# All adaLN modulation parts as TensorE products in four column groups, with eight weight slots loaded beside the first layer

**Profile.** How to read it: one execution, slowest core, us unless ns; L and a number is a source line. 1 busy time by engine, 2 the same in 40 slices (tenths; PEclk the granted TensorE clock), 3 DMA queues, 4 the chain that set the end, 5 groups by cost and what they waited for, 6 DMA issues and landing times.

```text
span 2472.7 us, 38175 instructions
## 1 busy us (share of the span) xinstructions
PE 2280.1 (92%) x11829; PEld 1690.6 (68%) x11829; DVE 1736.1 (70%) x3977; ACT 865.8 (35%) x1684; POOL 1162.8 (47%) x673
## 2 busy tenths in 40 slices
PE   6797998999877989999989889989999999999998
PEld 3686998999865433344459479989999964444443
DVE  7996798888654666666748856898887344455555
ACT  3354445666543100000043354656666520000002
POOL 1623587777774212222219535777777941111110
PEclk9898999999999999999999999989999999999999
DMA  7423357999999999999943023568999999999994
GB/s 305 166 94 119 111 180 261 366 370 366 388 406 403 368 402 401 404 401 408 409 136 117 9 69 111 156 218 323 367 369 365 396 380 381 408 401 403 409 402 183
DMA packets 182214, 737.64 MB, mean 298 GB/s; under 512 B 20448, under 2 KB 21600, under 8 KB 146656
## 3 DMA queue, kind: packets, MB, share of 16 engines
q1 hardware_dynamic: 116160, 394.42, 43.2%
q0 software_dynamic: 36864, 268.45, 27.6%
q10 hardware_dynamic: 29088, 73.54, 7.5%
HBM read 684.30 MB, written 52.04 MB: 298 GB/s over the span
## 4 chain that ended last, share of the span: by engine, by line
PE 58%; DVE 16%; DMA 15%; issue 5%; POOL 4%; ACT 2%; DVEq 0%; SPq 0%; ACTq 0%; POOLq 0%
PE ps L1836 27%; DMA raw<-in_v 9%; PE ps L1602 7%; PE ps L1603 7%; PE ps L1604 7%; PE ps L1821 5%; POOL w_lo L618 3%; DVE ga L1116 2%; DVE ps L1317 2%; DMA work<-in_uv,picked 1%; DVE ps L1398 1%; DVE work L1400 1%; PE ps L1774 1%; DMA w_lo<-g_dram 1%; DMA hots<-in_uv,picked 1%
## 5 line engine op out<-in xcount | busy, mean ns | idle before, releaser
L618 POOL TENSOR_TENSOR w_lo<-raw,w_hi 128x1024 fp32r<-128x1024 f32 x330 | 797.2, 2421 | 498.7 <-ACT w_hi L744 497.4
L1836 PE MATMUL ps<-raw,work 128*128 128x512 f32 x2048 | 900.4, 601 | 43.4 <-DMA raw<-in_v 38.5
L1602 PE MATMUL ps<-h_hi,w_hi 128*128 128x256 f32 (+1 forms) x2560 | 773.5, 302 | 36.4 <-POOL w_lo L618 35.9
L1836 PEld LDWEIGHTS ps<-raw,work 128*128 128x128 f32 x2048 | 390.6, 192 | 552.0 <-issue 517.7
L1603 PE MATMUL ps<-h_lo,w_hi 128*128 128x256 f32 (+1 forms) x2560 | 753.7, 294 | 0.0
L1604 PE MATMUL ps<-h_hi,w_lo 128*128 128x256 f32 (+1 forms) x2560 | 753.5, 294 | 0.0
L1602 PEld LDWEIGHTS ps<-h_hi,w_hi 128*128 128x128 f32 x2560 | 491.7, 192 | 49.1 <-POOL w_lo L618 45.6
L1603 PEld LDWEIGHTS ps<-h_lo,w_hi 128*128 128x128 f32 x2560 | 492.3, 192 | 0.0
L1604 PEld LDWEIGHTS ps<-h_hi,w_lo 128*128 128x128 f32 x2560 | 491.3, 192 | 0.0
L744 ACT ACTIVATE w_hi<-raw 128x1024 fp32r<-128x1024 f32 x330 | 347.4, 1055 | 88.7 <-DMA raw<-in_u 34.6
L998 ACT ACTIVATE ga<-ga (+1 forms) x256 | 53.0, 207 | 802.7 <-DVE hf L1459 220.2
(11 more groups left out here) (203 smaller groups left out, 2528.7 us busy)
## 6 DMA issues: line engine op xcount, KB each, us to landing
raw<-in_u SPq DMA_DIRECT2D x256, 512.0 KB, 5.3
raw<-in_v SPq DMA_DIRECT2D x256, 512.0 KB, 8.2
work<-in_mod_w SPq DMA_DIRECT2D x56, 512.0 KB, 10.2
a_dram<-ga ACTq DMA_DIRECT2D x96, 256.0 KB, 7.2
g_dram<-work ACTq DMA_DIRECT2D x16, 1536.0 KB, 9.3
work<-a_dram ACTq DMA_DIRECT2D x88, 256.0 KB, 8.5
hots<-in_mod_w SPq DMA_DIRECT2D x32, 512.0 KB, 3.7
raw<-in_wq SPq DMA_DIRECT2D x32, 512.0 KB, 3.5
```

The source lines that it names most:

```text
L618: nc.gpsimd.tensor_tensor(w_lo[:, m % RING, :], raw[:, m % RING, :], w_hi[:, m % RING, :].bitcast(F32), ALU.subtract).then_inc(lo_ready, 1)
L1602: mm(out, w_hi[:, s, cols], h_hi[:, k, first:], start=n == 0, stop=False)
L1836: last = mm(ps[:, Y_DENSE[NT - ND_TILES + t] + half, :], weights[:, t * P:(t + 1) * P], raw[:, s, half * 512:(half + 1) * 512], start=firs ...
```

**Old kernel.**

| what | value |
|---|---|
| median of 3 runs | 2467.99 us |
| profiled execution: own time, span | 2474.46 us, 2472.7 us |
| mean granted TensorE clock | 0.968 |
| PE, DVE, ACT, POOL busy | 92%, 70%, 35%, 47% of the span |
| chain that ended last | PE 58%, DVE 16%, DMA 15%, issue 5%, POOL 4%, ACT 2% |
| DMA | 737.64 MB, mean 298 GB/s |

**Computes.**

```python
def adaln(cvec, w, b):
    m = jax.nn.silu(cvec) @ w + b
    return jnp.split(m[:, None, :], 6, axis=-1)

for l in range(DEPTH):
    mp = adaln(c_ctx[None, :], mod_w[l], mod_b[l])      # context tokens
    ms = adaln(c, mod_w[l], mod_b[l])                   # latent tokens
    hp, hs = modulate(rms_norm(xp, g), mp[0], mp[1]), modulate(rms_norm(xs, g), ms[0], ms[1])
    op, os_ = attention_and_pool(hp, hs) if l == 0 else conformer_conv(hp, hs)
    xp, xs = xp + mp[2] * op, xs + ms[2] * os_
    hp, hs = modulate(rms_norm(xp, g2), mp[3], mp[4]), modulate(rms_norm(xs, g2), ms[3], ms[4])
    xp, xs = xp + mp[5] * peer(hp, ...), xs + ms[5] * peer(hs, ...)   # 16384 experts, top 16 of 8 heads
```

**Patch.** The 88 sums on VectorE go. All parts are products on TensorE, four k-blocks at a time: each of four 32-column groups of the array takes one k-block, with the silu'd conditioning columns as stationary operand (32 columns, two of them filled, their place shifted by the part) and the `mod_w` rows as moving operand of 2 x 512 columns. Eight such products are a "quad" of 2 MB. The two PSUM banks gather up to four parts; a copy by ScalarE to SBUF and eight small products (`fold_mods`) sum the four groups and turn the rows to columns, and VectorE adds the bias. All 96 blocks are loaded by the end of "wq" of layer 0, through eight slots: two quads and part 0 before the first projection, six quads beside "in", six beside "out", eight beside "wq". In the "v" sweep no modulation is loaded or summed. The first 2 x 512 KB of "in" weights come after the first sixteen blocks, and the transposition of the context rows (`h_rows`) stands behind the first 32 "u" blocks.

```diff
+MOD_GROUPS = ((0, 1), (2, 3, 4), (5, 6, 7), (8, 9, 10, 11))
+MOD_SLOTS = 8
+SLANT = 2 * (max(len(g) for g in MOD_GROUPS) - 1)
+MOD_BANK = 6
...
+            def mod_quad(m):                                        # SyncE
+
+                if m >= 2:
+                    sp.wait_ge(mod_used, m - 1)
+                for n in range(4 * m, 4 * m + 4):
+                    sp.dma_start(mod_slot(n), one(io["mod_w"], KC + n)).then_inc(mod_raw[n % MOD_SLOTS], 16)
...
-            conditioning()
-            for k in range(KC):
-                if k % 4 == 3:
-                    load("in", k // 4, k // 4)
-                sp.dma_start(shift_w[k], one(io["shift_w"], k)).then_inc(shift_loaded[k], 16)
-                mod_load(k)
-            load("in", 2, 2)
-            load("in", 3, 3)
+            for half in range(2):
+                for k in range(4 * half, 4 * half + 4):
+                    sp.dma_start(shift_w[k], one(io["mod_w"], k)).then_inc(shift_loaded[k], 16)
+                mod_quad(half)
+            for m in range(RING):
+                load("in", m, m)
...
             for m in range(RING, 10):
-                for _ in range(2):
-                    mod_load(n)
-                    n += 1
+                mod_quad(m - 2)
                 stream("in", m, 1, 1)
...
+            mod_quad(8)
+            mod_quad(9)
             for m in range(RING):
                 stream("out", RING + m, 1, 1)
-                mod_load(n + m)
+                mod_quad(10 + m)
...
+                    for m in range(RING, HS):
+                        stream("wq0", m, 1, 1)
+                        if m % 2:
+                            mod_quad(14 + m // 2)
...
-                    if layer == 0 and j >= 8 and j % 2:
-                        mods_of(0, j)
...
-                    late_mod(MSLOTS + k)                            # VectorE, beside "out"
-                    if k == KC - 1:
-                        dve.wait_ge(mod_ready, MOD_EARLY // MSLOTS)
-                        mod_scales([1])
                     residual("out", k)
...
-                    if layer == 0 and j >= 8:                       # VectorE, "v" sweep
...
-                        late_mods(0, j)
...
+            def four_rows(weights, k0, q, first, final=False):      # TensorE
+
+                for half in range(2):
+                    for g in range(4):
+                        last = mm(ps[32 * g:32 * (g + 1), MOD_BANK + half, :],
+                                  cvec[:, k0 + g, SLANT - 2 * q:SLANT - 2 * q + 32],
+                                  weights[g][:, half * 512:(half + 1) * 512], start=first, stop=final)
+                return last
+
+            def mod_quad(m):
+
+                for g in range(4):
+                    pe.wait_ge(mod_raw[(4 * m + g) % MOD_SLOTS], 16 * (4 * m // MOD_SLOTS + 1))
+                part = 1 + m // 2
+                n = [part in g for g in MOD_GROUPS].index(True)
+                q = MOD_GROUPS[n].index(part)
+                if m % 2 == 0 and q == 0:
+                    pe.wait_ge(mod_ready, n)
+                last = four_rows([mod_slot(4 * m + g) for g in range(4)], 4 * (m % 2), q, m % 2 == 0 and q == 0,
+                                 m % 2 == 1 and part == MOD_GROUPS[n][-1])
+                last.then_inc(mod_used, 1)
+
+            def fold_mods(n):
+
+                pe.wait_ge(mods_copied, n + 1)
+                count, _ = group_of_mods(n)
+                for k in range(KC):
+                    last = mm(ps[:, MOD_BANK, 2 * count * k:2 * count * (k + 1)], mod_rows[n][:, k * P:(k + 1) * P],
+                              fold[:, 0:2 * count], start=True, stop=True)
+                last.then_inc(mods_folded, 1)
...
+                    if c < 8:                                       # after "in" block c = 2 to 8
+                        mod_quad(c)
...
-                blocks("out", [*range(PAIRS, KC), *range(PAIRS)])
+                m, r = M0["out"], R0["out"]
+                project(0, 0, m, r, [*range(PAIRS, KC), *range(PAIRS)])
+                for j in range(1, 8):
+                    project(0, 0, m + j, r + j)
+                    if j < 7:
+                        mod_quad(7 + j)
...
+                    if layer == 0:                                  # "wq": two quads to four blocks
+                        mod_quad(14 + 2 * i)
                     for j in range(2, 4):
                         project(i, 4, m0 + j, r0 + j)
...
+                    if layer == 0:
+                        mod_quad(15 + 2 * i)
                     score(3)
```

More of the change, by code:

```diff
@@ L185, in constants @@
         "c_cos": np.cos(ang).astype(np.float32), "c_sin": np.sin(ang).astype(np.float32), "c_turn": turn,
+        "c_fold": np.tile(np.eye(32, dtype=np.float32)[:, :SLANT + 2], (4, 1)),
         "c_ident": np.eye(P, dtype=np.float32), "c_mask": mask, "c_inv": inv,
@@ L208, in build @@
         hots = sb("hots", [P, 4 * D])
-        sums = sb("sums", [P, MSLOTS, 2])
-        cvec = sb("cvec", [P, KC, 2])
+        cvec = sb("cvec", [P, KC, SLANT + 32])
+        fold = sb("fold", [P, SLANT + 2])
         keys = sb("keys", [P, HS, N_KEYS])
@@ L221, in build @@
         gb2 = sb("gb2", [P, KC, 2])
-        turn = sb("turn", [P, P])
         ident = sb("ident", [P, P])
@@ L257, in build @@
         diag = hots[:, 0:CONV_WIDTH * P].rearrange("p (j k) -> p j k", k=P)
-        mod_w = hots[:, :].rearrange("p (s d) -> p s d", s=MSLOTS)
-        c_all = keys[:, :, :].rearrange("p a k -> p (a k)").rearrange("p (g d) -> p g d", g=2)
         ga_flat = ga[:, :, :].rearrange("p a t -> p (a t)")
@@ L263, in build @@
         gate_s, dots, wgt = (ga_flat[:, 4 * ND + n * SLOTS:4 * ND + (n + 1) * SLOTS] for n in range(3))
-        c_ps = ps[:, 6:8, :].rearrange("p a b -> p (a b)")
-        unread = ga[:, :, :].rearrange("p a t -> p (a t)")[:, 0:D].bitcast(BF16).rearrange("p (g d) -> p g d", g=2)
         place = [0]
@@ L304, in build, with mod_slot @@
         pooled = region(NG, T)
+        turn = region(P)
+        beside_attention = [region(D) for _ in range(3)]
         shift_w = [work[:, start + n * D:start + (n + 1) * D] for start, count in ((qk_at, 3), (sums_at, 5))
                    for n in range(count)]
-        shift_rows = work[0:2, sums_at + 5 * D:sums_at + 6 * D]
-        assert qk_at + 3 * D <= v_at and sums_at + 6 * D <= place[0]
+        assert qk_at + 3 * D <= v_at and sums_at + 5 * D <= place[0]
+        keys_flat = keys[:, :, :].rearrange("p a k -> p (a k)")
+        res_at = 2 * NT * HS * TOPK + NT * HS * TOPK + NT * HS * N_KEYS + P // 2 + 4 * NT * P + 2 * NT * PEER_HEADS
+        behind_attention = [work[:, res_at + n * D:res_at + (n + 1) * D] for n in range(5)]
+        def mod_slot(n):
+            at = n % MOD_SLOTS
+            if at < 4:
+                return hots[:, at * D:(at + 1) * D]
+            if n >= sum(len(g) for g in MOD_GROUPS[:-1]) * KC - KC:
+                return behind_attention[at - 3]
+            return beside_attention[at - 4] if at < 7 else keys_flat[:, 0:D]
+        mod_rows = (ga_flat[:, 0:D],) * 3 + (behind_attention[0],)
         a_pad = region(KC, CONV_IN, at=0)
@@ L329, in build @@
         gsum = region(2, NT * PEER_HEADS)
+        assert place[0] == res_at
         res = region(RES, ND)
@@ L344, in build @@
         y_rows = region(NT, D, at=4096)
-        mod_late = region(MSLOTS, D, at=4096)
         small_loaded = sem("small_loaded")
@@ L350, in build @@
         first_loaded = sem("first_loaded")
-        c_loaded = sem("c_loaded")
-        mod_raw = [sem(f"mod_raw{j}") for j in range(MSLOTS)]
+        mod_raw = [sem(f"mod_raw{j}") for j in range(MOD_SLOTS)]
         raw_ready = [sem(f"raw_ready{j}") for j in range(RING)]
@@ L358, in build @@
         shift_loaded = [sem(f"shift_loaded{k}") for k in range(KC)]
[L359 to L362, removed]
+        mod_used = sem("mod_used")
+        mods_copied = sem("mods_copied")
+        mods_folded = sem("mods_folded")
         mod_ready = sem("mod_ready")
@@ L443, in one, with group_of_mods @@
             return ap[bass.ds(n, 1)].rearrange("a p n -> (a p) n")
+        def group_of_mods(n):
+            first, count = MOD_GROUPS[n][0] * KC, len(MOD_GROUPS[n])
+            return count, slice(first, first + count * KC)
         def mod_col(layer, part, k, group):
@@ L494, in gates @@
                              g_spans[:, bass.ds(i * 2 + span, 1), rows]).then_inc(g_loaded[span % 2], 16)
[L496 to L501, removed]
+            for dst, src in ((x[:, :, :], io["x"]), (cvec[:, :, :], io["c_cols"]), (mod_b[:, :], io["mod_b"]),
+                             (gains[:, :, :], io["gains"]), (ident[:, :], io["c_ident"]), (fold[:, :], io["c_fold"])):
@@ L511, in _ @@
+            for m in range(RING):
+                load("in", m, m)
             for dst, src in small:
                 sp.dma_start(dst, src).then_inc(small_loaded, 16)
-            n = MOD_FIRST
             for m in range(RING, 10):
```

(174 more changed lines are left out.)

**Outcome.** Faster: a run takes 1.2% less time than it did.

The changed kernel takes 2441.84 us (median of 4 runs, 2433.57 to 2442.3) against 2467.8 us before: a ratio of 0.988, 95% interval 0.9863 to 0.9896. Later runs beside the kernel before gave 2440.66 against 2472.86 us, 0.9874 (0.9853 to 0.9894). So the change is worth 26 to 32 us. The two profiled executions differ by 32.8 us, since the one of before, at 2474.46 us, lies 6.7 us above the median of before.

What follows compares the result with a forecast made beforehand. The prediction took DMA to bound layer 0's "v" sweep, with TensorE the limit once the modulation loads left. It summed 2468 - 42 (sweep) + 3 (front) = 2429 us, range 2408 to 2462 us.

Steps and rivals of the forecast that it cites:

- The main cause: Layer 0's "v" sweep: DMA engines are the limit; without 29.4 MB of modulation loads TensorE is, some 42 us less.
- Overlap of the four column groups: Modulation products ahead of the sweep: the four groups run beside each other, taken as 2.2 us a quad.
- The strongest way to the other side: Float32 products of the four groups run one behind another, 7.0 us a quad, kernel near 2530 us; chance of slower 0.14.
- The front: All ahead of layer 0's "v" sweep: takes over the modulation work and comes out about 3 us longer.
- Up to the first score: Start through "in": VectorE, the limit there, loses its sums; 10 us less up to the scores.
- Attention: Attention, between the scores and "out": 5 us less.
- "Out" and the norm behind it: In "out": VectorE loses its sums, but six quads bring 12.6 MB and blocks wait for loads; 3 us more.
- "Wq" to the last score: In "wq": PE is already busy throughout, so eight quads add 18 us in full.
- The folds: In the front, at "wq": folds and copies add 3 us.
- The sweep's floor: Layer 0's "v" sweep once TensorE is the limit: 128 x 8 records at 0.437 us, about 447 us.

**Why the prediction was right in the main and off in two steps.**

The prediction said 2429 us with a range of 2408 to 2462 us; the kernel took 2441.84 us.

**The main cause stands: layer 0's "v" sweep was bound by DMA traffic, and 56 modulation loads of 512 KB left it.** The sweep went from 490.8 to 449.9 us, 40.9 us less, where 42 were forecast. The changed kernel with these loads put back, unread, had a sweep of 491.7 us and took 2485 us; with the VectorE sums put back without loads it kept 447.9 us and 2437 us. So it was the loads, and the 136 us of VectorE time that the sums took in the sweep were worth nothing by themselves: VectorE was beside the path there. The forecast took the gain from TensorE's idle time and from its clock, and both are there: its idle time in the sweep fell from 34.3 to 6.3 us, and its busy time from 456.5 to 443.6 us, at a mean granted clock of 0.97 before and 0.99 after. That 42 came so near 40.9 is partly luck, as two errors in the sweep, told below, cancel.

**Overlap of the four column groups, forecast at 2.2 us a quad (the sixteen records of 2 MB of `mod_w`): 1.85 us measured.** The strongest way to the other side, that float32 products run one behind another at 7.0 us a quad, did not come about; with all products forced into one group a quad took 6.99 us and the kernel 2554 us, in one run. The Trainium skill, "TensorE: Matmul & The Clock Gate", section "Why this matters for your kernels", states that products of 32 columns placed in different column groups run beside each other, and gives 2.38 times for three of them at 512 columns. The trace agrees on the overlap, and for four groups in float32 it has 6.99 / 1.85 = 3.8 times.

**The front (all that stands ahead of the "v" sweep), forecast at 3 us longer: 9.7 us longer.** This step failed by its sum. Its terms were 10 less up to the scores, 5 less in attention, 3 more in "out", 18 more in "wq" and 3 more for folds: they add up to 9, not to 3. With 9 the forecast would have been 2435 us. Of the terms:
- Up to the first score: 7.2 us less instead of 10, and 5.3 of them ahead of the first "in" product. From that product to the first score the time went only from 57.2 to 55.3 us: VectorE with its sums had been the limit (busy for 55.4 of 57.2 us), but once they were gone TensorE was (busy for 54.1 of 55.3 us), with six quads of its own.
- Attention: 0.6 us less instead of 5. From the first score to the first "out" product VectorE was busy for 47.0 of 55.9 us before and for 42.3 of 55.3 us after, so 4.7 us of its work left, but the end came hardly sooner.
- "Out" and the norm behind it: 3.0 us more, as forecast, but by luck: TensorE set the pace (busy for 46.4 of 46.4 us in the stretch of "out"), not the loads (344 GB/s, below the 403 of the sweep).
- "Wq" to the last score: 14.3 us more instead of 18. Eight quads of 1.85 us are 14.8 us, in full on the path, since TensorE was busy for 74.8 of 75 us there before. The folds add nothing that can be seen: the start of "v" trails by 9.7 us where the last score trails by 9.5.

**The sweep's floor was set too high.** The forecast took 0.437 us a record, 447 us, from a piece of the chain with a granted clock of 0.98. The kernel before, run with neither modulation loads nor sums in its sweep, took 439.8 us for it, 0.4295 us a record, without one wait. The 10 us that the changed kernel leaves there are a cost that the forecast did not have, and they come from its own load queue: the change also moved the 1 MB of layer 1's keys from behind the sweep to its head. They go out at 791.5 us, as soon as the queue's wait for a store has ended, and ahead of the fifth "v" block at 791.9 us. TensorE, which holds four blocks of 3.5 us each, ran out at 798.2 us and waited until 802.1 us; in the next 3.9 us its granted clock was 0.57, mostly the lower of its two levels, and it began 5 records where 9 fit at full clock. A second wait followed. With the keys loaded behind the sweep instead, the sweep took 439.9 us and the kernel 2432.0 us, 8.6 us less than the changed kernel in the same set of runs. So the floor was 7 us too high, and the kernel stayed 10 us above its real floor: that is how the forecast of the sweep came out so close.

The medians lie 26 us apart in one set of runs and 32 us in another; the two traces account for 32.8 us between the executions that they show. Which part of the difference between these figures belongs to the chip and which to single executions (those of before span 10 to 12 us in the later sets) stays open.

**What to carry to other kernels.**

In a stretch that is bound by DMA, count the bytes that have no business there before the engine time of what they feed: the 29.4 MB, 73 us of transfers at 403 GB/s, were worth 41 us, up to where TensorE became the limit, and the 136 us of VectorE work nothing. Moving such work to an earlier stage costs what it adds to that stage's limiting engine, term by term, and the terms have to be added up. Look at what stands in a load queue among the first blocks of a streamed sweep: one load of 1 MB, issued behind a wait for a store, cost 8.6 us here.

**What the runs showed of the hardware.**

Products of four 32-column groups in float32, 128 rows deep, started within 0.02 us of each other, and sixteen records of 512 columns took 1.85 us, against 6.99 us in one group. The rounds of four began 0.43 to 0.45 us apart, about the 0.4295 us of a single record in the sweep, so the stationary loads of 110 ns added nothing that can be seen, although all groups use the same 128 rows. The DMA engines moved 403 GB/s over 336 us of the sweep before the change, and 411 GB/s over 336 us with the loads put back, into one core. The Trainium skill, "DMA: Bandwidth & Descriptors", section "Where 436 GB/s comes from", states a ceiling of 435 GB/s at the SBUF ports and takes about 358 GB/s as what binds between HBM and SBUF; the measured rate lies above the second figure and below the first, and the measurement decides.
